# Modulation batches in five slots, h tiles in pairs, and an earlier place for the first GLA head's transposed copies

**Profile.** How to read it: one execution, slowest core, us unless ns; L and a number is a source line. 1 busy time by engine, 2 the same in 40 slices (tenths; PEclk the granted TensorE clock), 3 DMA queues, 4 the chain that set the end, 5 groups by cost and what they waited for, 6 DMA issues and landing times. The chain is left out here.

```text
span 2831.2 us, 36958 instructions
## 1 busy us (share of the span) xinstructions
PE 2727.8 (96%) x13345; PEld 2072.1 (73%) x13345; DVE 1261.1 (45%) x1834; ACT 882.2 (31%) x1237; POOL 541.7 (19%) x631
## 2 busy tenths in 40 slices
PE   6799999999999999999987899999999999999997
PEld 3567777777788888888876667787778877787865
DVE  2134343333345455355544354544545453544544
ACT  1233222222233322233322434333424334423421
POOL 2110031001301113111123120221213120231123
PEclk7899999999999999999999999999999999999998
DMA  8777676666744555455544254654555464655453
GB/s 321 264 246 250 233 236 227 211 214 227 230 133 164 170 171 190 141 168 174 169 136 125 68 193 150 217 167 155 177 188 180 131 211 146 202 152 189 155 187 127
DMA packets 296656, 523.35 MB, mean 185 GB/s; under 512 B 26601, under 2 KB 125049, under 8 KB 295609
## 3 DMA queue, kind: packets, MB, share of 16 engines
q1 hardware_dynamic: 256450, 389.17, 42.1%
q0 software_dynamic: 40064, 132.31, 13.9%
HBM read 460.40 MB, written 60.96 MB: 184 GB/s over the span
## 5 line engine op out<-in xcount | busy, mean ns | idle before, releaser
L1522 PE MATMUL acc<-whi,hT_hi 128*128 128x512 f32 x2496 | 998.2, 400 | 2.9 <-POOL hT_lo L507 2.1
L1522 PE MATMUL acc<-whi,hT_lo 128*128 128x512 f32 x2496 | 975.1, 391 | 0.0
L1522 PE MATMUL acc<-wlo,hT_hi 128*128 128x512 f32 x2496 | 974.8, 391 | 0.0
L1034 DVE TENSOR_TENSOR wlo<-raw,whi 128x1024 fp32r<-128x1024 f32 x413 | 518.1, 1264 | 612.9 <-ACT whi L715 611.0
L715 ACT ACTIVATE whi<-raw 128x1024 fp32r<-128x1024 f32 x413 | 435.6, 1058 | 934.8 <-PE acc L1522 934.8
L1522 PEld LDWEIGHTS acc<-whi,hT_hi 128*128 128x128 f32 x2496 | 470.3, 188 | 172.2 <-issue 71.9
L1522 PEld LDWEIGHTS acc<-whi,hT_lo 128*128 128x128 f32 x2496 | 469.9, 188 | 101.0
L1522 PEld LDWEIGHTS acc<-wlo,hT_hi 128*128 128x128 f32 x2496 | 470.7, 189 | 91.2
L1045 DVE TENSOR_TENSOR wlo<-raw,whi 128x1024 fp32r<-128x1024 f32 x131 | 164.9, 1260 | 324.2 <-ACT whi L729 323.2
L1522 PE MATMUL acc<-whi,yT_hi 128*128 128x512 f32 x768 | 303.3, 395 | 1.2 <-DVE yT_lo L1159 1.2
L1522 PE MATMUL acc<-wlo,yT_hi 128*128 128x512 f32 x768 | 300.3, 391 | 0.0
(11 more groups left out here) (214 smaller groups left out, 1821.7 us busy)
## 6 DMA issues: line engine op xcount, KB each, us to landing
raw<-in_w_in_o SPq DMA_DIRECT2D x384, 256.0 KB, 3.0
state<-in_w_mod SPq DMA_DIRECT2D x128, 512.0 KB, 5.9
raw<-in_w_in_e SPq DMA_DIRECT2D x256, 256.0 KB, 2.9
raw<-in_w_in_e SPq DMA_DIRECT2D x96, 512.0 KB, 4.2
out<-state POOLq DMA_DIRECT2D x96, 512.0 KB, 3.2
raw<-in_w_mod SPq DMA_DIRECT2D x64, 512.0 KB, 6.0
state<-in_state_gla POOLq DMA_DIRECT2D x64, 512.0 KB, 5.1
raw<-in_w_out_o SPq DMA_DIRECT2D x128, 256.0 KB, 3.3
```

Of the source, the lines that this page charges most:

```text
L1034: dve.tensor_tensor(wlo[jj][:, :, :], raw[jj][:, :, :], whi[jj][:, :, :].bitcast(F32), ALU.subtract).then_inc(s["lo_ready"], 1)
L1522: return pe.matmul(out, lhsT, rhs, start=start, stop=stop, skip_group_check=True)
```

**Old kernel.**

- median of three runs: 2828.7 us
- the profiled execution: 2832.77 us, its span 2831.2 us, mean granted clock 0.983
- PE busy: 2727.8 us (96%)
- VectorE, ScalarE, GpSimd busy: 45%, 31%, 19%
- 3 matmul groups of acc with hT: 998.2, 975.1, 974.8 us
- 3 matmul groups of acc with yT: 303.3, 300.3, 300.1 us
- PE busy, tenths, first 12 of 40 slices (70.8 us each): 6 7 9 9 9 9 9 9 9 9 9 9
- granted clock in the same slices: 7 8 9 9 9 9 9 9 9 9 9 9
- DMA busy in the same slices: 8 7 7 7 6 7 6 6 6 7 4 4

**Task.**

```python
def modulate(x, c, norm_g, w_mod, b_mod):
    mod = jax.nn.silu(c) @ w_mod + b_mod
    shift, scale, gate = jnp.split(mod, 3, axis=-1)
    h = rms_norm(x, norm_g) * (1 + scale[:, None, :]) + shift[:, None, :]
    return h, gate[:, None, :]

def gla_block(S, inputs):
    q, k, v, gk = inputs
    b = jnp.cumsum(gk, axis=2)
    b_end = b[:, :, -1:, :]
    qf, kf = q * jnp.exp(b), k * jnp.exp(-b)
    scores = jnp.where(causal, jnp.einsum('bhtd,bhsd->bhts', qf, kf), 0.0)
    o = einsum('bhts,bhsv->bhtv', scores, v) + einsum('bhtd,bhdv->bhtv', qf, S)
    k_tail = k * jnp.exp(b_end - b)
    S_new = exp(b_end) * S + einsum('bhsd,bhsv->bhdv', k_tail, v)
    return S_new, o

def trunk(...):
    for l in range(DEPTH):                       # DEPTH = 2
        h, gate = modulate(x, c, norm_g[l], w_mod[l], b_mod[l])
        y = even_mixer(h, ...) if l % 2 == 0 else odd_mixer(h, ...)   # each starts with h @ w_in
        x = x + gate * y
    return rms_norm(x, final_g), ...
```

**Change tried.** The weights of a modulation batch go to one of five slots instead of three while the first 8 panels run (32 batches), and to one of three after that; the two new slots lie in the work area, the first where the vector c stands at the start, so the fourth batch is loaded only after c has been transposed, and the first load of the layer-norm weights waits until all 32 batches are used. ScalarE's order of work on the tiles of h changes: in even panels prompt, high, prompt, high, prompt, high; in the last four tiles of layer 0 and in all tiles of layer 1 two prompts and then two highs. In the first GLA head the copies of the transposed q and k, with three splits of weights among them, stand ahead of the exponentials. The order on TensorE is unchanged.

```diff
+SLOT = [nb % 5 if nb < 8 * NBATCH else (nb - 30) % 3 for nb in range(N_MOD * NBATCH)]
+TURN = [SLOT[:nb].count(SLOT[nb]) for nb in range(N_MOD * NBATCH)]
+LAST = [max([-1] + [n for n in range(nb) if SLOT[n] == SLOT[nb]]) for nb in range(N_MOD * NBATCH)]
...
-            tuple(state[c][:, :].rearrange("p (k n) -> p k n", k=GK) for c in (2 * i, 2 * i + 1)) for i in range(2)]
+            tuple(state[c][:, :].rearrange("p (k n) -> p k n", k=GK) for c in (2 * i, 2 * i + 1)) for i in range(2)] + [
+            (carve(1536, GK, W), carve(3584, GK, W)), (carve(4608, GK, W), carve(5760, GK, W))]
@@ SyncE, load_batch
-                at_least(sp, s["mod_used"], nb - len(MT) + 1)
+                at_least(sp, s["mod_used"], LAST[nb] + 1)
+                if nb == 3:
+                    sp.wait_ge(s["cT_full"], 1)
@@ GpSimd, gmlp
+                if h == 0:
+                    pool.wait_ge(s["mod_used"], 8 * NBATCH)
@@ ScalarE, modulation, even panels
-                        prompt(0, k0)
-                        for k in (k0 + 1, k0 + 2):
+                        for k in (k0, k0 + 1, k0 + 2):
                             prompt(0, k)
-                            high(0, k - 1)
-                        high(0, k0 + 2)
+                            high(0, k)
@@ ScalarE, modulation, the last four tiles (VectorE: sample, sample, split_main)
-                prompt(0, 12)
-                for k in (13, 14, 15):
-                    prompt(0, k)
-                    high(0, k - 1)
-                    if k < 15:
-                        split_main(k - 7)
-                high(0, 15)
+                for g in (6, 7):
+                    prompt(0, 2 * g)
+                    prompt(0, 2 * g + 1)
+                    high(0, 2 * g)
+                    high(0, 2 * g + 1)
+                    split_main(g)
@@ ScalarE, gla (def factors(): the exponentials, with split(r + 2, 0) only if not first)
+                if first:
+                    split(r + 2, 0)
+                else:
+                    factors()
                 if mid:
                     mid()
                     r, ai = r + 4, ai + 4
...
                     if t < 2:
                         split(r + 2, 1 + t)
+                if first:
+                    factors()
                 split(r + 2, 3)
@@ ScalarE, first_tiles
-                for k in range(KT):
-                    prompt(1, k)
-                    if k:
-                        high(1, k - 1)
-                    if k % 2 and k >= 3:
-                        split(r + (k - 3) // 2 // NSLOT, (k - 3) // 2 % NSLOT)
-                high(1, KT - 1)
+                for g in range(KT // 2):
+                    prompt(1, 2 * g)
+                    prompt(1, 2 * g + 1)
+                    high(1, 2 * g)
+                    high(1, 2 * g + 1)
+                    if g:
+                        split(r + (g - 1) // NSLOT, (g - 1) % NSLOT)
```

More of the change, by code:

```diff
@@ L380, in load_batch @@
                 nb = BATCH[q, b]
-                at_least(sp, s["mod_used"], nb - len(MT) + 1)
+                at_least(sp, s["mod_used"], LAST[nb] + 1)
+                if nb == 3:
+                    sp.wait_ge(s["cT_full"], 1)
                 for i in range(2):
                     k = 4 * b + 2 * i
-                    sp.dma_start(MT[nb % len(MT)][i], w_m[layer][:, k:k + GK, p * W:p * W + W])\
-                        .then_inc(mod_in[nb % len(MT)], 16)
+                    sp.dma_start(MT[SLOT[nb]][i], w_m[layer][:, k:k + GK, p * W:p * W + W])\
+                        .then_inc(mod_in[SLOT[nb]], 16)
             def panel(r, src):
@@ L927, in gla, with factors @@
                     gates()
[L929 to L934, removed]
-                    split(r + 2, 0)
[L936 to L944, removed]
+                def factors():
+                    act.wait_ge(s["dif_done"], h * 2 + 1)
+                    for sign, dst in ((GATE, qd), (-GATE, kd)):
+                        act.activation(dst[:, :, 0:SMP], ee[:, :, 0:SMP], ACT.Exp, scale=sign)
+                        last = act.activation(dst[:, :, SMP:NTOK], bb[:, :, SMP:NTOK], ACT.Exp, scale=sign)
+                    last.then_inc(s["exp_done"], 1)
+                    if not mid and not first:
+                        split(r + 2, 0)
+                    for n in range(2):
+                        level_exp(n)
+                    act.drain()
+                    for kt in range(KH):
+                        act.activation(ee[:, kt, 0:SMP], bb[:, kt, 0:SMP], ACT.Exp, scale=-GATE, bias=bend[:, kt:kt + 1])
+                    act.activation(ee[:, :, SMP:NTOK], ee[:, :, SMP:NTOK], ACT.Exp, scale=-GATE)
+                    act.activation(eb, bb[:, :, SMP:NTOK].rearrange("p k (b l) -> p k b l", l=LS)[:, :, :, LS - 1],
+                                   ACT.Exp, scale=GATE).then_inc(s["exp_done"], 1)
+                if first:
+                    split(r + 2, 0)
+                else:
+                    factors()
                 if mid:
@@ L1147, in modulation @@
                 selected(7, OB[0])
[L1148 to L1151, removed]
+                for g in (6, 7):
+                    sample(0, 2 * g)
+                    sample(0, 2 * g + 1)
+                    split_main(g)
             def turned(before, q0, wide=False):
@@ L1560, in batch @@
                 nb = BATCH[q, b]
-                pe.wait_ge(mod_in[nb % len(MT)], 32 * (nb // len(MT)) + 32)
+                pe.wait_ge(mod_in[SLOT[nb]], 32 * TURN[nb] + 32)
                 for i in range(4):
-                    ins = mm(mod_bank(q)[32 * i:32 * i + CROW, :], cT[:, 4 * b + i, :], MT[nb % len(MT)][i // 2][:, i % 2, :],
+                    ins = mm(mod_bank(q)[32 * i:32 * i + CROW, :], cT[:, 4 * b + i, :], MT[SLOT[nb]][i // 2][:, i % 2, :],
                              b == 0, b == NBATCH - 1)
```

**Outcome.** Run time went down by 1.1%.

The changed kernel took 2799.28 us, median of four runs (2796.66 to 2805.92), against 2828.65 us before (2828.3 to 2833.55): 29.4 us less, ratio 0.9894 with a 95% interval of 0.9882 to 0.9905. Its profiled execution took 2805.92 us (span 2804.3, granted clock 0.986) and is the slowest of its four. TensorE is busy 2725.0 us of it, before 2727.8: the same work, with less idle time around it.

The account below looks back on a forecast made before the run. The prediction took TensorE to set the end nearly everywhere, so removed TensorE waits count: 8 + 9.5 + 9 = 26.5 us, from 2828.7 to about 2802 us, range 2795 to 2812.

Parts of the forecast that it names:

- First GLA head: Start of that head: TensorE's 7.8 us wait on ScalarE's copies goes, clock adds 1 to 1.5, perhaps 1 returns; net 8 us.
- Tiles of layer 1: Tiles of h in layer 1: seven waits on the low half, 10.2 us, go by rounding within the pair; net 9.5 us.
- First stage: Start of the kernel: fewer waits on w_mod and the low half, less some new waits on ScalarE; net 9 us.
- The waits on w_mod: First stage: of TensorE's 24.7 us, only some 9 or 10 us, behind the 60 to 80 us stretch, can go.
- The clock: First stage: a little more gain from TensorE's clock, at 0.87, on top of the waits on w_mod.
- The 3 us back: First stage: high before the next prompt ties ScalarE to VectorE tile by tile, giving some 3 us of waits on ScalarE.
- The step that failed: Last tiles of the first stage: the wait for the low half, 2.1 us, falls by about half.

**Why the prediction was right, with steps in it that missed.**

The forecast was 2802 us, 26.5 us faster, in three terms; the measured median is 2799.28 us, 29.4 us faster (ratio 0.9894, 0.9882 to 0.9905). The main cause is that TensorE, which is busy 96% of the time and sets the end, lost waits in three separate places. Each part by itself on the kernel before gave, by the ratio of the run times, 12.2 us (five slots for the modulation weights), 11.6 us (tiles of layer 1 in pairs) and 10.5 us (transposed copies ahead of the exponentials). These add up to 34.3 us, more than the whole, in part because the first was run without the new order of the last four tiles, which costs; each of them is uncertain by about 4 us either way. A granule below is 18 matmuls of TensorE on one piece of weights.

**First GLA head, forecast 8 us: right, a little small.** The step was that the wait of 7.8 us on ScalarE's copies goes, 1 to 1.5 us come from the clock, and 1 us comes back because the exponentials end late. Measured is 9.35 us (37.57 to 28.22) from the head's first transposes to those of its key tails, and 9.36 with that part alone. 7.9 us are the wait, 1.45 us the clock. Nothing came back: the exponentials begin 8.2 us behind the first transposes (before, 6.5 us), and the diagonal scores, the first product that needs them and four granules behind those transposes, did not wait.

**Tiles of layer 1, forecast 9.5 us: right.** The step was that rounding the second tile of a pair in its own pair takes away seven waits on GpSimd's low half, 10.2 us. The waits are gone, and the time from the first tile of x of layer 1 to the first transposes of the GLA head fell from 72.55 to 62.73 us, 9.8; over all profiles it is 72.5 to 73.5 us without the pairs and 61.8 to 63.1 with them.

**First stage, forecast 9 us: right as a sum, in part by luck, with a step wrong in it.** It was put together from 9 to 10 us of waits on w_mod, the modulation weights, with a little from the clock, about 1 us from the last four tiles, and 3 us back because rounding each tile before the next one is modulated ties ScalarE to VectorE.

- The waits on w_mod fell from 24.7 to 14.5 us, 10.2. The reading that no slots help while the DMA engines are full, up to 60 us, and that they do behind that, where the engines stood at 0.64, was borne out: up to 60 us the waits went from 15.5 to 14.5 us, behind it from 9.2 us to none, and the DMA share from 60 to 80 us is 0.94.
- The lead at the last tile was larger than those waits: 12.85 us in the first pair of profiles, and 12.2 as the mean of three profiles with three slots (138.7 us) against five with five slots (126.6 us). The clock was undersized. Up to that tile TensorE was busy for 102.45 us before and 98.20 us after, for the same work (544 and 543 matmul records). In the means it is 100.4 and 96.2 us, so some 4 us came from more of the matmuls at full clock. That figure is not firm, as single profiles spread over 8 to 9 us in either group.
- The 3 us back were oversized. The rows in which TensorE waited for ScalarE, or for nothing that the profile shows, rose by 1.6 us, from 5.8 to 7.4 us, and to 7.1 with the slots alone and the old order of tiles. So most of that small loss comes with the slots and not with the order. With it the pair of profiles adds up: 10.2 us of waits and 4.2 of the clock less 1.6 are 12.8 of the 12.85 us.
- **The step that failed:** it said that the wait of 2.1 us for the low half of h at the last tiles falls by about half. Granule 6 of the first gMLP panel, the one on tiles 12 and 13, waits 2.1 us as before, now on the low half of its weight piece, since ScalarE rounds both tiles before that piece. And the order puts the split of piece 7 behind all four tiles, 2.7 us later against the granule than before. Its raw tile is loaded again only then, the split of piece 9 waits 3.98 us for that load, the gelu queued behind it is late, and TensorE waits 3.2 us for it. From the last tile of x to the first batch of modulation products within the gMLP stage, the changed kernel took 24.72 and 22.86 us in two profiles. Five profiles with the old order there have 19.61 to 21.11. With the old order put back into the changed kernel it was 19.72 and the wait was gone; with piece 7 alone moved forward it was 21.09 with 1.1 us of wait, so most of the cost, but not all, is that piece.

  By the means this part costs about 3.7 us (23.8 less 20.1) where 1 us of gain was forecast: 2.2 us more of waits, and 1.5 us more at half clock. The latter may not belong to the order, as one of the five profiles with the old order has it too (TensorE busy for 19.00 us there, in the other four 17.36 to 17.63, in the changed kernel 19.41 and 19.21).

The stage gave 12.2 - 3.7 = 8.5 us by the means, near the 9 us of the forecast, because a clock and a loss that were better than forecast made up for the last tiles.

The whole is then 12.2 - 3.7 + 9.8 + 9.35, about 27.6 us by stretches, against 29.4 measured by medians. The rest lies within what the first stage moves by from one execution to the next: two executions of the changed kernel differ by 9.5 us in their spans, 8.1 of them in that stage. For the same reason the loss at the end of the stage is shown by waits and stretches of traces only. The kernel with the old order there has a ratio of 0.9878 (0.9862 to 0.9895) to the kernel before, the changed one 0.9894 (0.9882 to 0.9905), and with piece 7 split early it is 0.9895, as for the changed kernel run beside it. Whether the order is worth 3 us of run time stays open.

**What to carry to other kernels.**

Where one engine sets the end, add up its waits by place, and for each ask which engine's order of work makes the operand late; here all three answers were an order or a buffer, never the amount of work. Here more buffers paid only in the stretch where the DMA engines had room (share 0.64, 9.2 us of waits gone) and hardly where they were full (1.01, 1.0 us gone), so read the DMA share window by window. When work on an in-order engine is regrouped, follow every item that is pushed back, also those that nobody waits for now: a split pushed back 2.7 us made the reload of its buffer, and through it a gelu, late enough to stall TensorE for 3.2 us two granules later.

**What the runs showed of the hardware.**

The first stage of one and the same program moves by several microseconds with the clock of TensorE. In one execution of the changed kernel the granted clock was 0.99 and 0.84 in the windows 60 to 80 and 80 to 100 us, and in another 1.00 in both; the first batch of modulation products within the gMLP stage came at 153.09 and 144.98 us. TensorE was busy for 98.20 and 90.75 us up to the last tile of x of layer 0, for the same work. In the rows the clock is one of two levels, 1.2 or 2.4 GHz: a matmul of 128x512 starts 0.43 us after the one before it at half clock, and 0.23 us after it at full clock. The change within one granule of the first of these executions:

```profile
85.24 0.63 PE L1535 MATMUL acc<-whi,hT_lo 128*128 128x512 f32 x1
85.66 0.63 PE L1535 MATMUL acc<-whi,hT_hi 128*128 128x512 f32 x1
...
87.23 0.40 PE L1535 MATMUL acc<-whi,hT_lo 128*128 128x512 f32 x1
87.47 0.39 PE L1535 MATMUL acc<-whi,hT_hi 128*128 128x512 f32 x1
```

The Trainium skill, TensorE: Matmul & The Clock Gate, section Part 1: The HAM clock gate, says of the count of matmuls at half clock that "it's run-variable" for the same kernel. These profiles agree: from 80 to 100 us the one had 0.84 and the other 1.00.

VectorE's subtraction for a weight piece took 1.22 us when GpSimd was idle, and 1.52 and 1.60 us where it started while GpSimd was subtracting a tile of h. VectorE and then GpSimd, in the changed kernel:

```profile
129.64 1.52 DVE L1058 TENSOR_TENSOR wlo<-raw,whi 128x1024 fp32r<-128x1024 f32 x1 [1.54 <-ACT whi L737]
```

```profile
128.12 1.96 POOL L513 TENSOR_TENSOR hT_lo<-work,hT_hi 128x384 fp32r<-128x384 f32 x2 [14.36 <-ACT hT_hi L763]
```

GpSimd's pair ends at 130.08 us, 0.44 us after VectorE began, and VectorE loses 0.3. The Trainium skill, SBUF — State Buffer, section Who interferes with whom, says that a tensor_tensor with both inputs in SBUF contends with GpSimd's reads; the trace agrees in kind. Here it counts, because granule 6 of the first gMLP panel (the 18 matmuls on weight piece 6) waited for just this subtraction.
